# Gate products moved from behind the decode into its units 30 to 61, with an earlier start of the decode's loads

**Trace summary.** How to read it: one execution, slowest core, us unless ns; L and a number is a source line. 1 busy time by engine, 2 the same in 40 slices (tenths; PEclk the granted TensorE clock), 3 DMA queues, 4 the chain that set the end, 5 groups by cost and what they waited for, 6 DMA issues and landing times.

```text
span 1499.2 us, 22645 instructions
## 1 busy us (share of the span) xinstructions
PE 1260.3 (84%) x9500; PEld 780.8 (52%) x9500; DVE 517.0 (34%) x862; ACT 252.9 (17%) x392; POOL 157.7 (11%) x227
## 2 busy tenths in 40 slices
PE   7999999848889765576999999969988888888783
PEld 4787456537677544454788885544333333333331
DVE  2023465646665875765111103432111010110103
ACT  2123444311121411111100002110000000000000
POOL 3000000051111421210000000010101010010000
PEclk9999999956766767666899999969999998999987
DMA  6124101065677999999971105059999999999985
GB/s 232 56 82 141 54 0 57 1 209 203 236 266 247 332 379 394 402 398 384 354 282 57 56 12 230 29 216 427 426 426 426 427 427 425 426 428 426 427 375 192
DMA packets 92132, 396.08 MB, mean 264 GB/s; under 512 B 14018, under 2 KB 22354, under 8 KB 71552
## 3 DMA queue, kind: packets, MB, share of 16 engines
q1 hardware_dynamic: 72784, 313.42, 53.0%
q0 software_dynamic: 15200, 78.29, 13.8%
q10 hardware_dynamic: 4048, 2.93, 0.6%
HBM read 386.19 MB, written 16.27 MB: 268 GB/s over the span
## 4 chain that ended last, share of the span: by engine, by line
PE 72%; DVE 8%; DMA 8%; issue 7%; ACT 2%; SPq 2%; POOL 1%; POOLq 0%; DVEq 0%; ACTq 0%
PE ps L1231 16%; PE ps L1056 8%; PE ps L739 8%; PE ps L1254 7%; DMA arena<-in_cache_v 5%; PE ps L742 5%; PE ps L1059 4%; PE ps L1118 4%; PE ps L878 3%; DVE arena L1894 3%; PE ps L912 2%; PE ps L1242 1%; SPq L410 1%; PE ps L1217 1%; PE ps L801 1%
## 5 line engine op out<-in xcount | busy, mean ns | idle before, releaser
L1231 PE MATMUL ps<-arena 128*64 128x512 f32 x512 | 256.4, 660 | 66.9 <-issue 65.5
L1232 PE MATMUL ps<-arena 128*64 128x512 f32 x512 | 256.8, 660 | 0.0
L1231 PEld LDWEIGHTS ps<-arena 128*64 128x64 f32 x512 | 74.8, 152 | 214.8 <-issue 212.5
L878 PE MATMUL ps<-arena 128*32 128x128 f32 x2048 | 103.2, 366 | 73.4 <-DVE arena L1894 63.0
L1894 DVE STREAM_TRANSPOSE arena<-arena 128x1024 f32<-128x1024 f32 x128 | 149.5, 1215 | 18.9 <-DMA arena<-in_cache_k,arena 18.9
L597 POOL DMA_INDIRECT arena<-in_cache_k,arena x64 | 66.2, 1035 | 578.3 <-DVE arena L1894 343.0
L878 PEld LDWEIGHTS ps<-arena 128*32 128x32 f32 x2048 | 79.9, 149 | 89.4 <-DVE arena L1894 72.0
L912 PE MATMUL ps<-arena 128*8 128x128 f32 x2048 | 91.6, 338 | 39.9 <-DMA arena<-in_cache_v 39.9
L1056 PE MATMUL ps<-mixers,arena 128*128 128x272 f32 x512 | 120.8, 397 | 0.0
L739 PE MATMUL ps<-mixers,arena 128*128 128x272 f32 x512 | 119.3, 393 | 0.0
L1056 PEld LDWEIGHTS ps<-mixers,arena 128*128 128x128 f32 x512 | 98.3, 193 | 20.9 <-issue 0.4
(11 more groups left out here) (358 smaller groups left out, 1443.3 us busy)
## 6 DMA issues: line engine op xcount, KB each, us to landing
arena<-in_cache_v SPq DMA_DIRECT2D x256, 256.0 KB, 4.6
arena<-in_w_gate_exp SPq DMA_DIRECT2D x32, 2048.0 KB, 32.5
arena<-in_w_up_exp SPq DMA_DIRECT2D x32, 2048.0 KB, 37.0
arena<-in_w_down_exp SPq DMA_DIRECT2D x22, 2048.0 KB, 38.0
mixers<-in_w_down_exp SPq DMA_DIRECT2D x10, 2048.0 KB, 37.3
arena<-in_w_in SPq DMA_DIRECT2D x7, 2048.0 KB, 10.0
arena<-in_w_in SPq DMA_DIRECT2D x8, 1024.0 KB, 15.3
arena<-expert_outs SPq DMA_DIRECT2D x4, 1024.0 KB, 8.2
```

Source lines behind the costliest of these rows:

```text
L878: last = mm(ps[32 * c:32 * c + 32, ZB, P * s:P * s + P], wq[:, m // SETS_OF % 2, 4 * c + x, :], d_kt[:, n % 2, 4 * c + x, :], start=x == 0 ...
L1231: mm(ps[0:BLK, 1 + u, :], own, wgv[w][:, k, :], start=k == 0, stop=k == KD - 1)
L1232: last = mm(ps[BLK:P, 1 + u, :], own, wuv[w][:, k, :], start=k == 0, stop=k == KD - 1)
```

**Timings so far.**

| what | value |
| --- | --- |
| time, median of 3 runs | 1500.93 us |
| time of the profiled execution | 1500.98 us |
| span of the profile | 1499.2 us |
| TensorE matmul, busy | 1260.3 us (84%) |
| VectorE busy | 517.0 us (34%) |
| ScalarE busy | 252.9 us (17%) |
| GpSimd busy | 157.7 us (11%) |
| DMA, bytes moved and mean rate | 396.08 MB, 264 GB/s |
| gate products, matmul records (L1056) | 512, 120.8 us busy |
| branch products, matmul records (L1059) | 256, 59.8 us busy |

**Computes.**

```python
def mixer_inputs(x, norm1_w, w_in, ...):
    h = rms_norm(x, norm1_w) @ w_in           # 1024 -> 3*512 + 4*512 + 2*1024 (gate_a, gate_b)
    ...
    return q_sb, k_sb, v_sb, q_hg, log_f, k_hg, i_hg, g_hg, gate_a, gate_b

def sb_decode(q, k_new, v_new, k_past, v_past, bias):
    z_past = jnp.einsum('bqhd,bkhd->bhqk', q, k_past)     # past keys through page_table
    ...
    a = stick_breaking_weights(z, mask)
    return (jnp.einsum('bhqk,bkhd->bqhd', a[..., :P], v_past)
            + jnp.einsum('bhqk,bkhd->bqhd', a[..., P:], v_new))

def mixer_output(x, o_sb, o_hg, g_hg, gate_a, gate_b, hg_norm_w, w_branch_a, w_branch_b, w_out):
    y_b = rms_norm(o_hg, hg_norm_w).reshape(B, T, 512) * jax.nn.silu(g_hg)
    ya = o_sb.reshape(B, T, 512) @ w_branch_a
    yb = y_b @ w_branch_b
    merged = jax.nn.sigmoid(gate_a) * ya + jax.nn.sigmoid(gate_b) * yb
    return x + merged @ w_out
# then a mixture of 32 experts, two chosen for each token
```

**Patch.**

- The 16 gate products are cut into 32 jobs (`GATE_JOBS`), one half of 272 tokens each. Job j runs in unit 30 + j of the decode: half of its steps before `unit_values`, half after `unit_scores`. It writes PSUM bank 0 or 1; the small product `other_losses` moves to bank 5 from set 6 on.
- The gates' weights are loaded in 16 pieces of 512 KB (128 columns, 512 bytes to a row) into three buffers, from SyncE's queue among the values of the decode. Before they were 8 pieces of 1 MB (256 columns), the first two of them at the decode's end and the others later.
- ScalarE makes the sigmoid as exp(-ln(1 + exp(-x))) and keeps all 16 results in the arena; the Sigmoid activations behind the decode and the table load after them are gone.
- Behind the decode only the 16 branch products are left, alternating between two pairs of PSUM banks; the first three take w_branch_b; one stands between the last `unit_values`, the others ahead of and behind `turn_values`. w_branch_b is asked for in the last rounds of the decode, w_branch_a behind the last scores. The loads of w_out's second half and of x move to match.
- At the decode's beginning the first value loads are issued two rounds sooner, the gathers of units 4 and 5 no longer wait for turned keys and stand ahead of GpSimd's mask work, VectorE turns the keys of units 0 and 1 before other work, and the loads of the HGRN2 states are spread over rounds 8 to 15 of the gathers.

```diff
 HG0 = 4
+GT0 = 30
+GATE_JOBS = 4 * KD
 CHUNK = 32
...
         mrg = carve(4096, KD, T)
-        m_sa = carve(8964, 2, T)
-        m_sb = carve(10052, 2, T)
+        gate_w = [carve(o, KD, P) for o in (8964, 10052, 11140)]
+
+        def sigmoid_of(m, e):
+            return carve((19200 + 2 * T * m if m < KD - 1 else 10052) + T * e, T)
+
         wab = [carve(0, CT, D), carve(28672, CT, D)]
-        gw = [[carve(19200 + 4096 * i + 2048 * e, KD, 256) for e in range(2)] for i in range(2)]
         x2 = [mixers[:, D * i:D * i + D] for i in range(4)] + [carve(11264, D)]
...
         GATE_AT = [7 * 512, 9 * 512]
+        IN_USES = [len(range(r, len(CHUNKS), 3)) for r in range(3)]
...
-            return 0 if m < SETS - 1 else HU
+            return 0 if m < 6 else HU
...
-        PRODUCTS = [(m, e) for m in range(2) for e in range(2)] + [(m, e) for m in range(2) for e in range(2, 4)] + [
-            (m, e) for m in range(2, KD) for e in range(4)]
+        PRODUCTS = [(0, 1), (1, 1), (2, 1)] + [(m + d, e) for m in range(KD) for d, e in ((0, 0), (3, 1)) if m + d < KD]
         def product_done(m, e):
-            return PRODUCTS.index((m, e)) + 1
+            return GATE_JOBS + PRODUCTS.index((m, e)) + 1
...
-            def gate_loads(q):
-
-                for e in range(2):
-                    c0 = GATE_AT[e] + 256 * q
-                    sp.dma_start(gw[q % 2][e], w_in[:, :, c0:c0 + 256]).then_inc(S(f"w_gate_{q % 2}"), 16)
+            def gate_load(x):
+
+                m, e = divmod(x, 2)
+                if x == 0:
+                    sp.wait_ge(S("sample_states"), NB)
+                elif x >= 3:
+                    sp.wait_ge(S("branch_products"), 2 * (x - 2))
+                c0 = GATE_AT[e] + P * m
+                sp.dma_start(gate_w[x % 3], w_in[:, :, c0:c0 + P]).then_inc(S(f"w_in_{x % 3}"), 16)
...
                     sp.wait_ge(S("keys_turned"), 2 * (n - 5))
-                if n == UNITS + 1:
-                    sp.wait_ge(S("yb"), 1)
-                    gate_loads(0)
+                if n >= GT0 - 2 and (n - GT0) % 2 == 0 and n - GT0 + 2 < GATE_JOBS:
+                    gate_load((n - GT0 + 2) // 2)
+                if n == UNITS + LAG - 2:
+                    sp.wait_ge(S("keys_turned"), 2 * UNITS)
+                    sp.dma_start(wab[1], w_br[1]).then_inc(S("w_branch_b"), 16)
+                if n == 3:
+                    sp.wait_ge(S("new_products"), 1)
+                    value_loads(0)
+                    value_loads(1)
                 if n == 4:
...
                     sp.wait_ge(S("new_rows"), 4)
-                if n in (4, 5, 6):
-                    value_loads(n - 4)
+                    value_loads(2)
                 if n >= LAG + 3:
...
             sp.wait_ge(S("unit_scores"), UNITS)
-            for e in range(2):
-                sp.dma_start(wab[e], w_br[e]).then_inc(S("w_branches"), 16)
-            gate_loads(1)
+            sp.dma_start(wab[0], w_br[0]).then_inc(S("w_branch_a"), 16)
...
             down_weights(0)
-            for q in range(2, KD // 2):
-                sp.wait_ge(S("branch_products"), product_done(2 * q - 3, 1))
-                gate_loads(q)
-            sp.wait_ge(S("branch_products"), product_done(5, 1))
-            sp.dma_start(carve(19200, 4, D), w_out[:, 4:KD, :]).then_inc(S("w_out"), 16)
-            sp.wait_ge(S("branch_products"), product_done(7, 1))
             for i in range(4):
                 sp.dma_start(x2[i], x_tok[i]).then_inc(S(f"tile_loaded_{i}"), 16)
-            sp.wait_ge(S("branch_products"), 4 * KD)
+            sp.wait_ge(S("merged"), 4)
+            sp.dma_start(carve(19200, 4, D), w_out[:, 4:KD, :]).then_inc(S("w_out"), 16)
+            sp.wait_ge(S("branch_products"), GATE_JOBS + 2 * KD)
             gate_up_weights(1)
+            sp.wait_ge(S("merged"), KD)
             down_weights(1)
...
                 col = SEQ_UNITS * (m // SETS_OF) + PER_SET * later + s
-                if n >= 3:
+                if n == 3 or n >= 6:
                     pool.wait_ge(S("keys_turned"), 2 * (n - 2))
+                elif n >= 4:
+                    pool.wait_ge(S(f"cache_k_{n % 3}"), 16)
                 pool.indirect_dma_start(
...
             pool.wait_ge(S("attn_weights"), H)
+            key_loads(4)
+            key_loads(5)
             key_loads(3)
...
             other_quarters(tri_ge, -1)
-            key_loads(4)
             nc.gpsimd.memset(flat(state[:, 0]), 0.0).then_inc(S("states_zero"), 1)
...
             st_out = a["new_hgrn_sample"][0].rearrange("b (c e) k v -> e k b c v", e=2)
-            for e in range(2):
-                for b in range(NB):
-                    pool.dma_start(state0[64 * e:64 * e + 64, b], st_in[e, :, b]).then_inc(S("states_loaded"), 16)
-            for n in range(5, 26):
+            for n in range(6, 26):
                 key_loads(n)
+                if n - 8 in range(NB):
+                    for e in range(2):
+                        pool.dma_start(state0[64 * e:64 * e + 64, n - 8], st_in[e, :, n - 8]).then_inc(S("states_loaded"), 16)
             pool.wait_ge(S("chunk_states"), 16)
...
-            def branch_product(m, e):
-
-                bank = 2 * e
-                if m:
-                    pe.wait_ge(S("gates_read" if e < 2 else "branches_read"), 2 * m - 1 + e % 2)
-                if e == 0 and m % 2 == 0:
-                    pe.wait_ge(S(f"w_gate_{m // 2 % 2}"), 32 * (m // 4 + 1))
-                for k in range(KD if e < 2 else CT):
+            def gate_steps(j, k0, k1):
+
+                x, hf = divmod(j, 2)
+                if k0 == 0:
+                    if hf == 0:
+                        pe.wait_ge(S(f"w_in_{x % 3}"), 16 * (IN_USES[x % 3] + x // 3 + 1))
+                    if j >= 2:
+                        pe.wait_ge(S("gates_read"), j - 1)
+                for k in range(k0, k1):
+                    last = mm(ps[:, hf, 0:TH], gate_w[x % 3][:, k, :], hT[:, k, TH * hf:TH * hf + TH],
+                              start=k == 0, stop=k == KD - 1)
+                if k1 == KD:
+                    last.then_inc(S("branch_products"), 1)
+
+            def branch_product(x):
+
+                m, e = PRODUCTS[x]
+                bank = 3 * (x % 2)
+                if x == 0:
+                    pe.wait_ge(S("gates_read"), GATE_JOBS)
+                    pe.wait_ge(S("yb"), 1)
+                    pe.wait_ge(S("w_branch_b"), 16)
+                if x >= 2:
+                    pe.wait_ge(S("branches_read"), x - 1)
+                for k in range(CT):
                     for hf in range(2):
-                        cols = slice(TH * hf, TH * hf + TH)
-                        if e < 2:
-                            last = mm(ps[:, bank + hf, 0:TH], gw[m // 2 % 2][e][:, k, P * (m % 2):P * (m % 2) + P],
-                                      hT[:, k, cols], start=k == 0, stop=k == KD - 1)
-                        else:
-                            last = mm(ps[:, bank + hf, 0:TH], wab[e - 2][:, k, P * m:P * m + P],
-                                      (osbT, ybT)[e - 2][:, k, cols], start=k == 0, stop=k == CT - 1)
+                        last = mm(ps[:, bank + hf, 0:TH], wab[e][:, k, P * m:P * m + P],
+                                  (osbT, ybT)[e][:, k, TH * hf:TH * hf + TH], start=k == 0, stop=k == CT - 1)
                 last.then_inc(S("branch_products"), 1)
...
                     turn_weights(m - 2)
+                if 0 <= n - GT0 < GATE_JOBS:
+                    gate_steps(n - GT0, 0, KD // 2)
                 if n >= LAG:
...
                 unit_scores(n)
+                if 0 <= n - GT0 < GATE_JOBS:
+                    gate_steps(n - GT0, KD // 2, KD)
                 if n == 1:
...
                 unit_values(n)
-            branch_product(0, 0)
             unit_values(UNITS - 6)
...
             unit_values(UNITS - 5)
+            branch_product(0)
             turn_weights(SETS - 1)
-            branch_product(0, 1)
             for n in range(UNITS - 4, UNITS):
                 unit_values(n)
+            branch_product(1)
             turn_values(1)
-            for e in range(2):
-                branch_product(1, e)
-
-
-            pe.wait_ge(S("w_branches"), 32)
+            branch_product(2)
+
+            pe.wait_ge(S("w_branch_a"), 16)
             pe.wait_ge(S("decoded"), NSET)
-            for m in range(KD):
-                for e in range(0 if m >= 2 else 2, 4):
-                    branch_product(m, e)
+            for x in range(3, 2 * KD):
+                branch_product(x)
...
+            def gates_out(j):
+                x, hf = divmod(j, 2)
+                own = sigmoid_of(*divmod(x, 2))
+                if j == 0:
+                    act.wait_ge(S("yb"), 1)
+                act.wait_ge(S("branch_products"), j + 1)
+                fn(own[:, TH * hf:TH * hf + TH], ps[:, hf, 0:TH], ACT.Exp, scale=-1.0).then_inc(S("gates_read"), 1)
+                if hf:
+                    act.wait_ge(S("gates_read"), j + 1)
```

(49 more changed lines are left out.)

**Outcome.** Run time went down by 5.8%.

With the change the kernel takes 1414.94 us (median of 4 runs, 1413.16 to 1417.46) against 1501.36 us before in the same measurement: ratio 0.9425, 95% interval 0.9408 to 0.9442, or 86 us less. The profiled execution took 1413.16 us. Two executions among those of the experiments lie outside the rest, one at 3011.5 us with the decode's start undone and one of the kernel before at 1519.96 us, and the ratios leave them out.

What follows compares the result with a forecast made beforehand. The prediction took TensorE as the bound behind the decode and the cache's loads as the bound within it. Its terms, -117 + 48 - 8 + 4 = -73 us, gave 1428 us, range 1400 to 1456 us.

Steps and rivals of the forecast that it cites:

- The gates leave the tail, -117 us: Behind the decode: sixteen gate products, two of which take 14.67 us, leave the end's path, 117 us less.
- TensorE's need of 6.1 us a unit: Within the decode: with a 3.67 us gate job in each of 32 units, TensorE needs about 6.1 us against 5.2 us.
- The clock: Within the decode: TensorE nearly without gaps should keep the full clock; scores took 1.94 us after a wait, 1.05 us unbroken.
- the prediction's rival: Decode clock stays at 0.66: 9.2 us a unit, 0.3 us more from held-back values, 138 us, 1510 us; chance of slower 0.03.
- Two close bounds, 6.7 us a unit or +48 us: Within the decode: TensorE and DMA queues, both near 6 us, together give 6.7 us a unit, 48 us over 32 units.
- The shorter rows, 30 us of DMA time in place of 21: Gate weight loads in the decode: 8.4 MB take 21 us at 405 GB/s, perhaps 30 us with shorter rows.
- The sooner start, -8 us: Decode's beginning: starting sooner takes away about 8 us of the 10 us wait for gathered keys at 325 us.
- Fillers between the last values, +4 us: At the decode's end: shorter fillers between the last values expose about 4 us.

**Why the prediction was right, and which of its terms were off.**

The main cause of the outcome: fourteen gate products and one branch product that TensorE worked off behind the last values, at full clock and with nothing to wait for, have left the path to the end. The time from the last values to the last branch product fell from 162.8 to 55.7 us, by 107.1 us. With this move alone, and the sooner start of the decode undone, the kernel took 1425 us, 75 us less than before. Within the decode the same work cost 38.1 us, because it went where TensorE had been waiting for the cache and ran at a clock of 0.71, and the decode sooner reached the units concerned, by 16.7 us in the profiled execution.

- **The gates leave the tail, -117 us.** Two products took 14.67 us in the chain before, so sixteen 117.4 us. This term was right in size: the fourteen behind the last values and the one branch product moved ahead make 14 x 7.33 + 3.67 = 106.3 us of the 107.1 us. The other two gate products had stood between the last values and are told with the fillers below.
- **TensorE's need of 6.1 us a unit.** This size was right: with 13 of 16 pieces of weights not loaded, and again with all loaded but asked for two rounds later, the stretch took 195.7 us for 32 units, 6.12 us a unit, with TensorE busy for 153 of 156 us. Of the 38.1 us, 29.6 are this bound.
- **The clock.** The prediction held that TensorE, nearly without gaps, keeps the full clock in the decode. The granted clock rose from 0.71 to 1.00 in the window from 542 to 698 us, from a mix of the levels of 1.2 and 2.4 GHz to the upper one throughout, and the scores took 1.06 us where they had taken 1.94 us after a wait. How much hangs on this can only be estimated: with a clock left at 0.66 the prediction's rival had 9.2 us a unit for TensorE, 4 us over the 5.2 us before, and 32 x 4 = 128 us would have eaten the whole gain. (With its further 0.3 us a unit the rival's 138 us in place of 48 us give 1518 us by the prediction's own sum, not the 1510 us stated there.) The Trainium skill, TensorE: Matmul & The Clock Gate, section "Part 1: The HAM clock gate", says that the slow clock is the resting state and that activity lifts it; the trace agrees, 0.71 with TensorE busy for 63% of the window and 1.00 with 93%.
- **Two close bounds, 6.7 us a unit or +48 us.** Too high by 10 us: the unit took 6.38 us. The surcharge of 0.6 us for bounds that meet was a guess; measured, it is 204.2 - 195.7 = 8.5 us in one trace and 5.4 us in another, 0.2 to 0.3 us a unit. It vanished in two ways. With the pieces asked for two rounds later in SyncE's queue, the waits for a free weights buffer ahead of the values' loads were gone and all bytes stayed (195.7 us, at 382 against 367 GB/s). With 13 pieces not loaded their bytes were gone and the waits stayed, 75.3 us of them in a window of 156 us (195.7 us too). So, as far as one trace each shows, neither the bytes nor the waits cost this time alone; it takes both. The prediction's rival had named such waits, at 0.3 us a unit, but the forecast gave them no term.
- **The shorter rows, 30 us of DMA time in place of 21.** The 9 us had no row behind them, and they were not seen: with 4 KB rows instead of 512 bytes the stretch took 201.2 us, against 204.2 and 201.1 us in two traces of the change. The Trainium skill, DMA: Bandwidth & Descriptors, section "Specifications", gives 512 bytes as the smallest transfer that still runs at line rate; this run agrees within its 3 us of spread.
- **The sooner start, -8 us.** Too small by half in this trace. Unit 5 began 10.8 us sooner, about the wait for gathered keys that the prediction had read; but unit 30 began 16.7 us sooner, and with the start alone undone it began at 534.4 us, 18.3 us later, and the last values ended 17.5 us later. The step that was off was to take one wait for the whole of the start. Of the further 6 us, 4.6 arise in unit 14, which took 7.9 us at a granted clock of 0.87 against 12.5 us at 0.50 before, with the same work. That part is not safely the change's: of eight traces with the sooner start four had the short unit 14 and four the long one, and unit 30 began at 512.0 to 521.8 us against 532.8 us, 11 to 21 us sooner. Whether the sooner start makes the short unit likelier is open.
- **Fillers between the last values, +4 us.** Fillers are products that TensorE does between the last values while it would otherwise wait; the prediction held that with fewer of them 4 us of waiting come to light. Too small as well: 9.3 us are left when the 117.4 us are taken from the 1.0 + 107.1 us by which the two parts behind unit 62 shrank. Before, two gate products stood between the last values for 9.45 + 7.34 = 16.8 us. Now one branch product does: TensorE first waits 8.7 us for w_branch_b, which is asked for at 739.8 us and lands at 750.0 us, and then needs 6.8 us for the product, which takes 3.9 us a little later; the granted clock is 0.57 from 750 to 757 us. So the part from unit 62 to the last values hardly shrank, 42.5 to 41.5 us. This is read from the trace; no run moved that load.

With these sizes the sum is -117.4 + 38.1 - 16.7 + 9.3 = -86.7 us, which is the trace's own difference up to the last branch product, as the 9.3 us are its remainder; the medians differ by 86.4 us. The -73 us of the prediction came from the right parts. Two terms that were set too cautiously, +48 for +38 and -8 for -17, outweighed the one that was set too low, +4 for +9; that the misses partly cancelled was luck.

**What to carry to other kernels.**

Work that TensorE does alone at the end can be moved under a stretch in which it waits for loads, even if its time there nearly fills the unit: price the stretch by TensorE's work at full clock, since filling the gaps also brought the clock up here, from 0.71 to 1.00, and made the old work in these units 28 us cheaper. Then look at what shares a queue: a load that waits for its buffer holds back the loads issued behind it, so ask for it when its buffer is already free; here two rounds later took off the 40 us of waits in the queue and 5 to 8 us of the stretch, though the time of the kernel does not show this gain clear of its spread. With two close bounds, cut each alone and both together before concluding that the rest is fixed: here fewer bytes alone gave -8.5 us, less work alone +7 us, both -20 us. And compare starts over several traces: one unit fell at either level of the clock and moved everything behind it by 5 us.

**What the runs showed of the hardware that was not expected.**

- Less work on TensorE did not shorten the same stretch: with half of each gate job it took 211.6 us against 201 to 204 us. TensorE waited for values six times in 156 us, up to 9.5 us at a time, its granted clock was 0.86, and the queues moved only 342 GB/s. A part of this may be spread between executions: that kernel's four times lie between 1407.0 and 1422.2 us, and the traced one is the longest. How much longer the stretch is in general stays open.
- The same work at the same place of the program ran at either level of the clock. In unit 14 the same 148 records took 7.9 us at a granted clock of 0.87 in one trace of the whole change, and 12.5 us at 0.50 in the trace of a kernel that differs from it only in when it asks for weights from round 34 on.
- Spread differs from kernel to kernel without a rule that these runs show: without the 13 pieces four times lie within 1.9 us (1405.70 to 1407.57), the whole change spread over 4.3 us on one chip and 12.4 us on another, and with the pieces asked for later, where TensorE is as busy as without them, it is 8.0 us.
